# Router logits moved into the merge, the token table by one-hot matmuls, and a negative maximum in one instruction

## The chip, the core and the metric

One core of a Trainium2 chip runs the whole program. Its engines work side by side and meet on semaphores: TensorE (PE, with its weight loads as PEld), VectorE (DVE), ScalarE (ACT), GpSimd (POOL) and SyncE (SP), which here only issues DMAs. The metric is the device time of one execution in microseconds, as the median of the runs.

## The reference, cut to what matters

The kernel computes one block of a streaming encoder on 2048 tokens of width 1024, in fp32:

```
h = rmsnorm(x);  proj = h @ w_in
ya = sliding_window_attention(proj) @ w_o_a        # 8 heads, 2 key/value heads, sinks
yb = chunk_attention(proj, rel_bias) @ w_o_b       # 8 heads, 9 chunks of 64 keys
  scores = q k^T / 8 + bias;  probs = softmax(scores)
x  = x + (gate_a * ya + gate_b * yb) @ w_out
h2 = rmsnorm(x)
g_logits = h2 @ w_rg + b_rg (4 groups);  e_logits = h2 @ w_re + b_re (32 experts)
group = argmax(g_logits);  two best of the 8 experts in it, weights p_group * softmax(top 2)
x  = x + sum over the two of weight * (silu(h2 @ Wg[e]) * (h2 @ Wu[e])) @ Wd[e]
out = rmsnorm(x)
```

## The kernel before

The program is a row of stages. Each owns its on-chip memory and semaphores, and all engines meet at a barrier between two: project, attend_b (the chunked attention), attend_a (the window attention), merge, route, experts, combine. Most large matmuls are done in three passes of a reduced fp32 type (high and low parts of the operands); the router's are plain fp32.

**attend_b** works on 128 units: 4 pairs of heads, two heads in each, 16 query tiles per head. For a unit TensorE makes the scores; VectorE adds the bias and takes the maximum in one instruction with its accumulator (`biased`, L674), then a second small instruction (L680) negates the maximum (and takes in the sink, where there is one; attend_b has none); ScalarE does the exponential with that as its bias (L597); TensorE transposes the probabilities (L784), and multiplies them with the values (L802, L804). Scores are ahead of the rest by three units, maxima by two, exponentials by one.

**merge** goes over 8 blocks of 256 tokens, two token tiles (t) in each. In a block TensorE runs over eight output slabs o of the branch projections (L1426 to L1428, 24 matmuls of 256 columns each), then transposes the attention rows of the next block (`turn_att`, L1410), then makes the output projection of both token tiles (L1444, into `o_ps`). Per slab VectorE multiplies with the gates (L1364), GpSimd adds the two branches (L1301), ScalarE rounds to the high part (L1331), and VectorE makes the low part (L1376). Per token tile VectorE adds the residual (L1384), ScalarE squares and sums (L1335), a chain of tiny instructions makes the inverse root, and VectorE makes h (L1389). ScalarE's own queue stores x2 and h2 to DRAM (L1337, L1339); each engine's queue is in program order. The 16 weight slabs are loaded and split once, at the beginning.

**route** reads h2 back tile by tile, four buffers deep. TensorE transposes a tile (L1622, 8 transposes of 128 columns), ScalarE copies it out of PSUM (L1608), TensorE multiplies it with the router's weights (L1636, 8 matmuls of 36 columns, each as two instructions in the trace), VectorE adds the bias (L1674). When all 16 tiles are in, VectorE picks groups and experts for all tokens at once in a serial chain (each instruction waits for the one before), TensorE counts with two triangular and all-one matmuls (L1648, L1650), and VectorE works out for each token and each of its two experts a place in an expert-ordered list (`slot_f`). GpSimd scatters the token numbers into a table in DRAM by these places, one indirect DMA for each token tile and expert choice:

```
for t in range(NT):
    for k in range(2):
        pool.indirect_dma_start(
            out=table, out_offset=bass.IndirectOffsetOnAxis(ap=place[k][:, t:t + 1], axis=0),
            in_=ids[:, t:t + 1], in_offset=None).then_inc(scattered, 16)
pool.wait_ge(scattered, 16 * (2 * NT + 1))
pool.dma_start(tab[:], table.rearrange("(t p) a -> t (p a)", p=P)).then_inc(table_in, 16)
```

TensorE transposes what is read back (L1653), and VectorE writes it as whole numbers to `routes.token` (L1747). SyncE loads the first expert's weights behind the last h2 tile.

**experts** gathers the rows of a tile by `routes.token` with an indirect DMA, transposes them, and runs them through their expert. **combine** gathers the two results of each token and adds them.

Of the kernel before, what the change touches and what calls it, by code (L numbers as in the profile page):

```python
# [31 lines left out]
P = 128  # L32
# [340 lines left out]
def attend(nc, tag, q_rows, k_rows, v_rows, head_of, shared_kv, key_tiles, bias, sinks, ident, att, att_col, blank=None):  # L373
# [13 lines left out]
    with Stage(nc, tag) as st:  # L387
# [192 lines left out]
        def _(act):  # L580
# [72 lines left out]
        def _(dve):  # L653
# [10 lines left out]
            def biased(j, u):  # L664
# [3 lines left out]
                if u % NT == 0 and not shared_kv:  # L668
# [5 lines left out]
                dve.tensor_tensor_reduce(prob[u % 4][:, :w], s_ps[:, :w], bias_sb[hh][:, skip:], 1.0, -3e38,  # L674
                                         ALU.add, ALU.max, top[:, column(u)]).then_inc(maxed, 1)
                dve.wait_ge(maxed, j * UNITS + u + 2)
                if with_sink:
                    dve.wait_ge(const_in, CONSTS)
                floor = sink[:, ds(head_of(j, hh), 1)] if with_sink else -3e38
                dve.tensor_scalar(neg[:, column(u)], top[:, column(u)], floor, -1.0,  # L680
                                  ALU.max, ALU.mult).then_inc(neg_done, 1)
# [516 lines left out]
def merge(nc, x, att, gates, w_mix, norm_ffn, ident, x2, h2):  # L1198

    with Stage(nc, "mg") as st:  # L1200
# [46 lines left out]
        h_out = st.sem("h_out")  # L1247
# [4 lines left out]
        def _(sp):  # L1252
            sp.dma_start(g_row[:], norm_ffn.partition_broadcast(P)).then_inc(const_in, 16)
            sp.dma_start(idt[:], ident).then_inc(const_in, 16)
            def load_att(i):
                for t in range(2):
                    sp.dma_start(att_in[t][:], att[ds(i * MB + t * P, P), :]).then_inc(att_ready[t], 16)
# [34 lines left out]
            sp.wait_ge(h_out, 16 * NT + 16)  # L1292
# [12 lines left out]
        def _(act):  # L1305
            act.sem_inc(h_out, 16)
            for t in range(2):
                act.sem_inc(x2_out[t], 16)
# [13 lines left out]
            split(0)  # L1322
            att_hi(0)
            split(KD)
            with act.Fori(0, NBLK) as i:
                for o in range(KD):
# [4 lines left out]
                    act.activation(mix_hi[:, o, :], mixed[o % 2][:], ACT.Copy).then_inc(mix_hi_done, 1)  # L1331
                att_hi(i + 1)
                for t in range(2):
                    act.wait_ge(x2_done, i * 4 + 2 * t + 6)
                    act.activation(junk[:], x_t[t][:], ACT.Square, accum_out=stat[t][:, 0:1]).then_inc(ssq_done, 1)  # L1335
# [6 lines left out]
        def _(dve):  # L1342
# [27 lines left out]
            with dve.Fori(0, NBLK) as i:  # L1370
# [914 lines left out]
```

## Time and profile before

| | |
|---|---|
| median of 3 runs | 3031.63 us (3024.8 to 3031.88) |
| the profiled execution's own time | 3054.76 us |
| its span, first to last instruction | 3053.3 us |
| TensorE busy | 2597.7 us (85%) |
| VectorE busy | 1391.9 us (46%) |
| ScalarE busy | 1107.9 us (36%) |
| GpSimd busy | 693.7 us (23%) |
| mean granted clock of TensorE | 0.866 |
| moved by DMA | 507.87 MB, 166 GB/s in the mean |

Busy times are sums over the span; matmuls are pipelined, so that a busy TensorE need not be at its peak. The granted clock is the share of 2.4 GHz that TensorE got: 1.00 or 0.50, and values between are means over a stretch. In the rows a line number (L1426) is one of the kernel before, an arrow `out<-in` names the tiles, and `[1.85 <-PE ...]` is idle time ahead of the instruction and what ended it. Times are in us from the start of the span.

### The profile page before, as it was taken

Reading aid. Unit: us, or ns where it says so; the run is one execution under the profiler, and the core shown is the slowest. Engines: PE = TensorE matmul, PEld = TensorE weight load, DVE = VectorE, ACT = ScalarE, POOL = GpSimd, SP = SyncE. Lnnn points to the kernel's source line nnn. Section 1 sums busy time; section 2 is a strip of 40 time slices with the busy share of each in tenths; the row PEclk is TensorE's granted clock in tenths of the full one; section 3 lists DMA queues with packets and bytes.
Section 4 is the critical chain, followed back from the end, with each engine's and each line's share of the span. In section 5 each row is a group of like instructions: output and inputs, shape, how many; then the busy total and the mean of one; then the engine's idle time right before and its main releaser. Section 6 shows DMA issues by size and latency. Waiting matters only on the chain. (4 is left out here: it accounts for less than half of the span.)

```text
span 3053.3 us, 40640 instructions
## 1 busy us (share of the span) xinstructions
PE 2597.7 (85%) x13149; PEld 2238.3 (73%) x13150; DVE 1391.9 (46%) x2350; ACT 1107.9 (36%) x1810; POOL 693.7 (23%) x650
## 2 busy tenths in 40 slices
PE   3999999999878888498499999762999999999950
PEld 2788888888668777498488888751888888888840
DVE  7100000000067777344432333122775768697858
ACT  4111111121155555353321212112564646576632
POOL 4000044441011010243010101004332323243342
PEclk6999999999978988555599999655999999999985
DMA  3121245442233333355533333333886768798868
GB/s 132 49 82 62 89 141 161 138 158 90 75 78 80 67 70 84 85 162 197 166 117 117 131 117 131 113 112 109 300 308 220 287 253 308 252 391 329 319 242 332
DMA packets 217200, 507.87 MB, mean 166 GB/s; under 512 B 53328, under 2 KB 70736, under 8 KB 212848
## 3 DMA queue, kind: packets, MB, share of 16 engines
q1 hardware_dynamic: 179440, 380.09, 37.1%
q0 software_dynamic: 26320, 85.56, 8.1%
q10 hardware_dynamic: 11376, 41.42, 3.5%
q8 instruction: 33, 0.54, 0.1%
q14 instruction: 31, 0.25, 0.0%
HBM read 390.03 MB, written 116.97 MB: 166 GB/s over the span
## 5 line engine op out<-in xcount | busy, mean ns | idle before, releaser
L327 DVE TENSOR_TENSOR pj_w_lo<-pj_w_raw,pj_w_hi 128x1024 fp32r<-128x1024 f32 x34 | 42.6, 1255 | 662.5 <-ACT pj_w_hi L266 662.3
L354 PE MATMUL pj_bank<-pj_hT_hi,pj_w_hi 128*128 128x512 f32 x1088 | 291.8, 390 | 3.5 <-DVE pj_w_lo L327 3.5
L354 PE MATMUL pj_bank<-pj_hT_lo,pj_w_hi 128*128 128x512 f32 x1088 | 291.6, 390 | 0.0
L354 PE MATMUL pj_bank<-pj_hT_hi,pj_w_lo 128*128 128x512 f32 x1088 | 291.1, 389 | 0.0
L354 PEld LDWEIGHTS pj_bank<-pj_hT_hi,pj_w_hi 128*128 128x128 f32 x1088 | 204.7, 188 | 46.3 <-issue 3.9
L354 PEld LDWEIGHTS pj_bank<-pj_hT_lo,pj_w_hi 128*128 128x128 f32 x1088 | 204.8, 188 | 42.6
L354 PEld LDWEIGHTS pj_bank<-pj_hT_hi,pj_w_lo 128*128 128x128 f32 x1088 | 204.7, 188 | 42.5
L1847 POOL TENSOR_TENSOR ex_wd_lo<-weights_raw_d,ex_wd_hi 128x1024 fp32r<-128x1024 f32 x64 | 194.4, 3058 | 131.5 <-ACT ex_wd_hi L1872 131.5
L1937 DVE TENSOR_TENSOR ex_wd_lo<-weights_raw_d,ex_wd_hi 128x1024 fp32r<-128x1024 f32 x64 | 169.1, 2681 | 9.8 <-ACT ex_wd_hi L1872 9.8
L802 PE MATMUL b_o_ps<-b_v_st,b_pt_hi 128*128 128x128 f32 x560 | 159.4, 315 | 10.2 <-DVE b_pt_lo L686 10.2
L277 ACT ACTIVATE pj_f_out<-pj_bank 128x512 f32<-128x512 f32 x72 | 37.2, 604 | 343.5 <-PE pj_bank L354 343.5
L1426 PE MATMUL mg_y_ps<-mg_aT_hi,mg_w_hi 128*128 128x256 f32 x512 | 147.5, 288 | 9.1 <-DVE mg_gated L1364 7.0
L2002 PE MATMUL ex_g_ps<-ex_wg_hi,ex_xT_hi 128*128 128x512 f32 x360 | 143.2, 398 | 13.8 <-DVE ex_wd_lo L1937 13.8
L558 POOL TENSOR_TENSOR b_k_st<-b_k_raw,b_k_st 64x512 fp32r<-64x512 f32 x36 | 45.7, 1273 | 476.7 <-ACT b_k_st L587 476.7
L804 PE MATMUL b_o_ps<-b_v_st,b_pt_lo 128*128 128x128 f32 x560 | 153.9, 306 | 0.0
L2002 PE MATMUL ex_y_ps<-ex_wd_hi,ex_aT_hi 128*128 128x512 f32 x368 | 149.4, 406 | 1.6 <-DVE ex_aT_lo L1943 1.6
L1301 POOL TENSOR_TENSOR mg_mixed<-mg_gated 128x256 f32<-128x256 f32 x64 | 52.1, 820 | 433.0 <-DVE mg_gated L1364 433.0
L1931 DVE TENSOR_TENSOR ex_wg_lo<-weights_raw_g,ex_wg_hi 128x1024 fp32r<-128x1024 f32 x128 | 147.9, 1215 | 3.6 <-ACT ex_wg_hi L1872 3.6
L1931 DVE TENSOR_TENSOR ex_wu_lo<-weights_raw_u,ex_wu_hi 128x1024 fp32r<-128x1024 f32 x128 | 148.0, 1216 | 2.2
L1872 ACT ACTIVATE ex_wg_hi<-weights_raw_g 128x1024 fp32r<-128x1024 f32 x128 | 124.6, 1050 | 63.5 <-PEq L65 63.5
L1427 PE MATMUL mg_y_ps<-mg_aT_lo,mg_w_hi 128*128 128x256 f32 x512 | 146.5, 286 | 0.0
L1428 PE MATMUL mg_y_ps<-mg_aT_hi,mg_w_lo 128*128 128x256 f32 x512 | 146.3, 286 | 0.0
(242 smaller groups left out, 6351.2 us busy)
## 6 DMA issues: line engine op xcount, KB each, us to landing
weights_raw_g<-in_w_exp_gate_dram SPq DMA_DIRECT2D x128, 512.0 KB
weights_raw_u<-in_w_exp_up_dram SPq DMA_DIRECT2D x128, 512.0 KB
weights_raw_d<-in_w_exp_down_dram SPq DMA_DIRECT2D x128, 512.0 KB
scratch_ys<-ex_y ACTq DMA_DIRECT2D x47, 512.0 KB, 4.5
scratch_feat<-pj_f_out SPq DMA_DIRECT2D x36, 512.0 KB, 3.5
pj_w_raw<-in_w_feat_dram SPq DMA_DIRECT2D x34, 512.0 KB, 4.5
scratch_gates<-pj_f_out SPq DMA_DIRECT2D x32, 512.0 KB, 3.5
scratch_ys<-a_zeros POOLq DMA_DIRECT2D x32, 512.0 KB, 16.5
```

Source lines behind the costliest of these rows:

```text
L354: last = pe.matmul(eight[4 * p + b][:], w[p][:, k * P:(k + 1) * P], h[:, k, b * NB:(b + 1) * NB], start=(k == 0 and n == 0), stop=(k == KD ...
L802: pe.matmul(o[:, :P], pt_hi[u % 2][:, cols], v_st[hh][:, first + i, :, :].rearrange("p a d -> p (a d)"), start=(i == 0), stop=False)
L804: last = pe.matmul(o[:, :P], pt_lo[u % 2][:, cols], v_st[hh][:, first + i, :, :].rearrange("p a d -> p (a d)"), start=False, stop=(i == m ...
L1301: pool.tensor_tensor(mixed[o % 2][:], gated[o % 2][:, :MB], gated[o % 2][:, MB:], ALU.add).then_inc(mixed_done, 1)
L1426: pe.matmul(y, w_hi[:, k, cols], aT_hi[:, k, :], start=(k % 4 == 0), stop=False)
L1427: pe.matmul(y, w_hi[:, k, cols], aT_lo[:, k, :], start=False, stop=False)
L1428: last = pe.matmul(y, w_lo[:, k, cols], aT_hi[:, k, :], start=False, stop=(k % 4 == 3))
L1847: pool.tensor_tensor(wd_lo[p][:, j, :], raw.buffer[2][j][:], wd_hi[p][:, j, :], ALU.subtract).then_inc(d_lo_pool, 1)
L1872: act.activation(slabs(dst, m, j), raw.buffer[m][j][:], ACT.Copy).then_inc(done, 1)
L1931: dve.tensor_tensor(slabs(lo, m, j), raw.buffer[m][j][:], slabs(hi, m, j), ALU.subtract).then_inc(lo_done, 1)
L1937: dve.tensor_tensor(wd_lo[p][:, j, :], raw.buffer[2][j][:], wd_hi[p][:, j, :], ALU.subtract).then_inc(d_lo_dve, 1)
L2002: last = pe.matmul(out, xT_parts[x][:, k, :], w_parts[w][:, k, cols], start=(k == 0 and c == 0), stop=(k == xT_parts[2] - 1 and c == 2))
```

## The change

Three things are changed.

In attend_b the instruction with the accumulator computes -(scores + bias) and its minimum, which is the negated maximum. The second instruction goes, and ScalarE's exponential takes the scores with a scale of -1. It waits for the first instruction's semaphore. The branch with sinks stays as it was; no stage uses it.

The router's logits are made in merge. After slabs 2 and 4 of block i TensorE transposes the h of the two token tiles of block i-1 into `o_ps`, ScalarE copies them (`copy_h`), after slabs 3 and 5 TensorE multiplies them with the router's weights, and VectorE adds the bias into `routes.logit`, which now outlives the stage. Block 0 is written out ahead of the loop without this, and the last two tiles follow the loop. h has two buffers in place of one, which are two of the buffers of the raw weights; the square is written there too. Two constant loads move from route to merge.

In route the loads, transposes and matmuls of the logits are gone, and so are the table in DRAM, its clearing and the scatters. VectorE splits each place into a tile and a row, makes one-hot matrices of both (the one of tiles multiplied by the token number), and 32 matmuls of 64 columns add up `row_hot^T @ tile_hot` in PSUM, which is the table.

```diff
@@ attend: exp and biased
-                act.wait_ge(neg_done, j * UNITS + u + 1)
+                if with_sink:
+                    act.wait_ge(neg_done, j * UNITS + u + 1)
+                else:
+                    act.wait_ge(maxed, j * UNITS + u + 2)
                 act.activation(prob[u % 4][:, :w], prob[u % 4][:, :w], ACT.Exp, bias=neg[:, column(u)],
-                               accum_out=total[:, column(u)]).then_inc(exped, 1)
+                               scale=1.0 if with_sink else -1.0, accum_out=total[:, column(u)]).then_inc(exped, 1)
...
+                else:
+                    dve.tensor_tensor_reduce(prob[u % 4][:, :w], s_ps[:, :w], bias_sb[hh][:, skip:], -1.0, 3e38,
+                                             ALU.add, ALU.min, neg[:, column(u)]).then_inc(maxed, 1)
@@ merge
+H_STEPS = (2, 4)
+L_STEPS = (3, 5)
...
+        h_t = w_raw
         w_raw = w_raw + x_t
-        h_t = st.sb("h_t", [P, D])
-        junk = st.sb("junk", [P, D], BF16)
+        hT = st.sb("hT", [P, KD, P])
+        w_r = st.sb("w_r", [P, KD, LOGITS])
+        b_r = st.sb("b_r", [P, LOGITS])
...
+            sp.dma_start(w_r[:], w_router.rearrange("p (k n) -> p k n", k=KD)).then_inc(const_in, 16)
+            sp.dma_start(b_r[:], b_router.partition_broadcast(P)).then_inc(const_in, 16)
...
+            def copy_h(i, t):
+                act.wait_ge(h_turned, i * 2 + t + 1)
+                act.wait_ge(logit_mm, i * 2 + t + 1)
+                for b in range(2):
+                    last = act.activation(hT[:, 4 * b:4 * b + 4, :], o_ps[t][b][:].rearrange("p (k t) -> p k t", k=4),
+                                          ACT.Copy)
+                last.then_inc(hT_done, 1)
...
                     act.activation(mix_hi[:, o, :], mixed[o % 2][:], ACT.Copy).then_inc(mix_hi_done, 1)
+                    if behind and o in H_STEPS:
+                        copy_h(i - 1, H_STEPS.index(o))
...
+            def logits(i, t):
+                dve.wait_ge(logit_mm, i * 2 + t + 2)
+                dve.tensor_tensor(routes.logit[:, ds(i * 2 + t, 1), :].rearrange("p a n -> p (a n)"),
+                                  o_ps[t][0][:, :LOGITS], b_r[:], ALU.add).then_inc(logit_done, 1)
...
                     if o + 1 < KD:
                         gate(i, o + 1)
+                    if behind and o in L_STEPS:
+                        logits(i - 1, L_STEPS.index(o))
...
+            def turn_h(i, t):
+                pe.wait_ge(h_done, i * 2 + t + 3)
+                for k in range(KD):
+                    last = pe.transpose(o_ps[t][k // 4][:, (k % 4) * P:(k % 4 + 1) * P],
+                                        h_t[t][:, k * P:(k + 1) * P], idt[:])
+                last.then_inc(h_turned, 1)
+
+            def route_h(i, t):
+                pe.wait_ge(hT_done, i * 2 + t + 1)
+                for k in range(KD):
+                    last = pe.matmul(o_ps[t][0][:, :LOGITS], hT[:, k, :], w_r[:, k, :], start=(k == 0), stop=(k == KD - 1))
+                last.then_inc(logit_mm, 1)
...
                     last.then_inc(y_done, 1)
+                    if behind and o in H_STEPS:
+                        turn_h(i - 1, H_STEPS.index(o))
+                    if behind and o in L_STEPS:
+                        route_h(i - 1, L_STEPS.index(o))
...
+            over_block(0, False)
+            with pe.Fori(1, NBLK) as i:
+                over_block(i, True)
+            for t in range(2):
+                turn_h(NBLK - 1, t)
+                route_h(NBLK - 1, t)
@@ route, TensorE
-            pe.wait_ge(table_in, 16)
-            pe.transpose(l_ps[0][:, :MAX_TILES], tab[:], idt[:MAX_TILES, :MAX_TILES]).then_inc(table_turned, 1)
+            for k in range(2):
+                pe.wait_ge(row_hot_done, k + 1)
+                pe.wait_ge(tile_hot_done, k + 1)
+                for t in range(NT):
+                    last = pe.matmul(token_ps[:, :MAX_TILES], row_hot[k][:, t, :], tile_hot[k][:, t, :],
+                                     start=(k == 0 and t == 0), stop=(k == 1 and t == NT - 1))
+            last.then_inc(token_done, 1)
@@ route, VectorE
-                then(dve.tensor_copy(place[k][:], slot_f[:, k, :]))
...
+            then(dve.tensor_copy(slot_i[:], slot_f[:]))
+            then(dve.tensor_single_scalar(slot_i[:], slot_i[:], 7, ALU.arith_shift_right))
+            then(dve.tensor_copy(tile_f[:], slot_i[:]))
+            then(dve.scalar_tensor_tensor(row_f[:], tile_f[:], -float(P), slot_f[:], ALU.mult, ALU.add))
+            dve.wait_ge(const_in, 48)
+            for k in range(2):
+                dve.tensor_tensor(row_hot[k][:], place_row[:].unsqueeze(1).broadcast_to([P, NT, P]),
+                                  over(row_f[:, k, :], P), ALU.is_equal).then_inc(row_hot_done, 1)
+                then(dve.tensor_tensor(tile_is[k][:], place_row[:, :MAX_TILES].unsqueeze(1).broadcast_to(
+                    [P, NT, MAX_TILES]), over(tile_f[:, k, :], MAX_TILES), ALU.is_equal))
+                dve.tensor_tensor(tile_hot[k][:], tile_is[k][:], over(ids[:], MAX_TILES),
+                                  ALU.mult).then_inc(tile_hot_done, 1)
             then(dve.memset(routes.token[:, MAX_TILES:], 0))
-            then(dve.tensor_copy(routes.token[:, :MAX_TILES], l_ps[0][:, :MAX_TILES]))
+            dve.wait_ge(token_done, 1)
+            then(dve.tensor_copy(routes.token[:, :MAX_TILES], token_ps[:, :MAX_TILES]))
```

## Rows read from the trace of the kernel before

**Rows 1.** Busy time by stage: us, then engine busy (count), granted clock, DMA share, GB/s.

```profile
855.00:1260.00 405.00, 344.10 (x2252) 316.12 (x2252) 304.02 (x832) 222.40 (x464) 40.81 (x32) 0.82 0.30 68
1512.00:1940.00 428.00, 393.69 (x2432) 355.34 (x2432) 151.85 (x296) 92.31 (x167) 52.13 (x64) 0.95 0.36 122
1952.00:2032.00 80.00, 76.92 (x369) 76.77 (x367) 4.66 (x32) 17.69 (x32) 0.00 (x0) 0.50 0.44 156
2120.00:2950.00 830.00, 822.55 (x3808) 669.83 (x3808) 619.69 (x584) 483.35 (x573) 246.93 (x153) 1.00 0.79 288
```

**Rows 2.** Timeline at the hand-over from merge to route: start, length, instruction.

```profile
1938.41 0.34 ACTq L1339 DMA_DIRECT2D scratch_h<-mg_h_t  x1
...
1942.11 0.34 SPq L1566 DMA_DIRECT2D rt_w_r<-in_w_router_dram  x1
```

**Rows 3.** Timeline of VectorE in route.

```profile
2029.40 0.53 DVE L1677 MEMSET rt_prio<- 128x16 f32 x4
2055.07 0.17 DVE L1743 TENSOR_SCALAR routes_slot<-rt_slot_f 128x16 uint32<-128x16 f32 x1
2100.36 0.06 DVE L1746 MEMSET routes_token<- 128x2 uint32 x1 [45.11 <-PE rt_l_ps L1653]
2102.26 0.48 DVE L1967 MEMSET ex_a<- 128x512 f32 x1 [1.59 <-PEq L65]
```

**Rows 4.** Timeline of GpSimd in route, the first of 32 scatters.

```profile
2056.19 1.04 POOL L1596 DMA_INDIRECT scratch_table<-rt_ids,rt_place  x1 [112.86 <-DVEq L1744]
```

**Rows 5.** Timeline of TensorE in route, one token tile of sixteen.

```profile
1955.12 1.95 PE L1622 MATMUL rt_t_ps<-rt_idt,rt_h_in 128*128 128x128 f32 x8
1956.86 3.47 PE L1636 MATMUL rt_l_ps<-rt_w_r,rt_hT 128*128 128x36 f32 x16
1960.14 1.95 PE L1622 MATMUL rt_t_ps<-rt_idt,rt_h_in 128*128 128x128 f32 x8
```

**Rows 6.** Timeline of TensorE in experts, eight transposes at the full clock.

```profile
2136.96 1.03 PE L2017 MATMUL ex_x_ps<-ex_idt,ex_x_in 128*128 128x128 f32 x8
2137.75 0.48 PE L2002 MATMUL ex_y_ps<-ex_wd_hi,ex_aT_hi 128*128 128x512 f32 x1
```

**Rows 7.** Groups of instructions by line: busy us, mean ns, idle before.

```profile
L1931 DVE TENSOR_TENSOR ex_wg_lo<-weights_raw_g,ex_wg_hi 128x1024 fp32r<-128x1024 f32 x128 | 147.9, 1215 | 3.6 <-ACT ex_wg_hi L1872 3.6
L1937 DVE TENSOR_TENSOR ex_wd_lo<-weights_raw_d,ex_wd_hi 128x1024 fp32r<-128x1024 f32 x64 | 169.1, 2681 | 9.8 <-ACT ex_wd_hi L1872 9.8
L1608 ACT ACTIVATE rt_hT<-rt_t_ps 128x512 f32<-128x512 f32 x32 | 17.4, 594 | 69.9 <-PE rt_t_ps L1622 69.9
```

**Rows 8.** Timeline of TensorE in the window attention, 66 columns.

```profile
1304.80 0.40 PE L1171 MATMUL a_o_ps<-a_v_st,a_pt_hi 128*128 128x66 f32 x1
1305.01 0.40 PE L1172 MATMUL a_o_ps<-a_v_st,a_pt_hi 128*128 128x66 f32 x1
```

**Rows 9.** Merge: timeline of VectorE and TensorE, then a 10 us window.

```profile
1799.88 0.69 DVE L1364 TENSOR_TENSOR mg_gated<-mg_y_ps,mg_g_in 128x512 f32<-128x512 f32 x1 [1.85 <-PE mg_y_ps L1428]
1802.76 0.69 DVE L1364 TENSOR_TENSOR mg_gated<-mg_y_ps,mg_g_in 128x512 f32<-128x512 f32 x1 [1.85 <-PE mg_y_ps L1428]
...
1806.07 1.71 PE L1410 MATMUL mg_t_ps<-mg_idt,mg_att_in 128*128 128x128 f32 x8 [2.48 <-DVE mg_aT_lo L1356]
...
1800.00:1810.00 10.00, 7.52 (x45) 6.61 (x44) 5.03 (x9) 3.00 (x6) 1.68 (x2) 0.83 0.40 137
```

**Rows 10.** Chunked attention: timeline, TensorE's waits, one 6 us window.

```profile
1057.44 0.15 DVE L680 TENSOR_SCALAR b_neg<-b_top 128x1 f32<-128x1 f32 x1
...
1057.62 0.83 ACT L597 ACTIVATE b_prob<-b_prob,b_neg 128x640 f32<-128x640 f32 x1 [1.24 <-DVE b_neg L680]
...
PE b_s_ps L767 <- DVE b_top L674: 15.7, 20, 1.5
PE b_pt_ps L784 <- ACT b_prob L597: 14.4, 9, 2.1
...
1048.00:1054.00 6.00, 4.08 (x33) 3.41 (x32) 4.11 (x12) 2.46 (x7) 0.00 (x0) 1.00 0.00 0
```

More of the change, by code:

```diff
@@ L1195, with __init__, merge @@
 OUT_SLABS = 16
-def merge(nc, x, att, gates, w_mix, norm_ffn, ident, x2, h2):
+GROUPS = 4
+PER_GROUP = 8
+EXPERTS = GROUPS * PER_GROUP
+LOGITS = GROUPS + EXPERTS
+MAX_TILES = 2 * SEQ // P + EXPERTS
+BIG = 3e38
+class Routes:
+    def __init__(self, st):
+        self.slot = [st.sb(f"slot{k}", [P, NT], U32) for k in range(2)]
+        self.weight = [st.sb(f"weight{k}", [P, NT]) for k in range(2)]
+        self.logit = st.sb("logit", [P, NT, LOGITS])
+        self.token = st.sb("token", [P, MAX_TILES + 2], U32)
+        self.first = st.sb("first", [1, EXPERTS], I32)
+        self.last = st.sb("last", [1, EXPERTS], I32)
+H_STEPS = (2, 4)
+L_STEPS = (3, 5)
+def merge(nc, x, att, gates, w_mix, norm_ffn, w_router, b_router, ident, x2, h2, routes):
     with Stage(nc, "mg") as st:
@@ L1246, in merge @@
         x2_out = [st.sem(f"x2_out{p}") for p in range(2)]
-        h_out = st.sem("h_out")
+        h_out = [st.sem(f"h_out{p}") for p in range(2)]
+        h_turned, hT_done = st.sem("h_turned"), st.sem("hT_done")
+        logit_mm, logit_done = st.sem("logit_mm"), st.sem("logit_done")
         block = st.block()
@@ L1369, in _, with over_block @@
             split(KD)
-            with dve.Fori(0, NBLK) as i:
+            def over_block(i, behind):
                 gate(i, 0)
@@ L1386, in _ @@
                     inverse_rms(dve, stat[t], i * 2 + t, root_done, rstd_done)
-                    dve.wait_ge(h_out, (i * 2 + t) * 16 + 16)
-                    dve.scalar_tensor_tensor(h_t[:], x_t[t][:], stat[t][:, 4:5], g_row[:],
+                    dve.scalar_tensor_tensor(h_t[t][:], x_t[t][:], stat[t][:, 4:5], g_row[:],
                                              ALU.mult, ALU.mult).then_inc(h_done, 1)
+            over_block(0, False)
+            with dve.Fori(1, NBLK) as i:
+                over_block(i, True)
+            for t in range(2):
+                logits(NBLK - 1, t)
         @block.tensor
@@ L1416, in _, with over_block @@
             pe.wait_ge(w_lo_done, KD)
-            with pe.Fori(0, NBLK) as i:
+            def turn_h(i, t):
[9 more added lines that the diff above has]
+                last.then_inc(logit_mm, 1)
+            def over_block(i, behind):
                 pe.wait_ge(a_lo_done, i * 4 + 6)
@@ L1446, in _ @@
                     last.then_inc(out_done, 1)
[L1450 to L1455 removed]
+            over_block(0, False)
+            with pe.Fori(1, NBLK) as i:
+                over_block(i, True)
+            for t in range(2):
+                turn_h(NBLK - 1, t)
+                route_h(NBLK - 1, t)
 FRONT = 2
@@ L1483, in load_weights, with route @@
             "a p n -> (a p) n")).then_inc(raw.ready[m][j], 16)
-class Routes:
-    def __init__(self, st):
-        self.slot = [st.sb(f"slot{k}", [P, NT], U32) for k in range(2)]
-        self.weight = [st.sb(f"weight{k}", [P, NT]) for k in range(2)]
-        self.token = st.sb("token", [P, MAX_TILES + 2], U32)
-        self.first = st.sb("first", [1, EXPERTS], I32)
-        self.last = st.sb("last", [1, EXPERTS], I32)
-def route(nc, h2, w_router, b_router, ident, strict_upper, token_ids, table, routes, weights, raw):
-    with Stage(nc, "rt") as st:
-        h_in = [st.sb(f"h_in{p}", [P, D]) for p in range(4)]
-        hT = [st.sb(f"hT{p}", [P, KD, P]) for p in range(2)]
-        w_r = st.sb("w_r", [P, KD, LOGITS])
-        b_r = st.sb("b_r", [P, LOGITS])
-        idt = st.sb("idt", [P, P])
+def route(nc, strict_upper, token_ids, places, routes, weights, raw):
+    with Stage(nc, "rt") as st:
         upper = st.sb("upper", [P, P])
@@ L1554, in route @@
         slot_f = st.sb("slot_f", [P, 2, NT])
-        place = [st.sb(f"place{k}", [P, NT], U32) for k in range(2)]
         cnt_i = st.sb("cnt_i", [P, EXPERTS], I32)
@@ L1616, in _ @@
         def _(pe):
[L1617 to L1644 removed]
+            pe.wait_ge(const_in, 48)
+            pe.wait_ge(zeroed, 1)
             pe.wait_ge(count_asked, 1)
@@ L1667, in over @@
                 return ap.unsqueeze(2).broadcast_to([P, NT, m])
-            dve.wait_ge(const_in, 80)
-            with dve.Fori(0, NT // 2) as i:
-                for p in range(2):
-                    dve.wait_ge(logit_mm, i * 2 + p + 1)
-                    hold(dve, held)
-                    dve.tensor_tensor(logit[:, ds(i * 2 + p, 1), :].rearrange("p a n -> p (a n)"),
-                                      l_ps[p][:, :LOGITS], b_r[:], ALU.add).then_inc(logit_done, 1)
             for g in range(GROUPS):
@@ L2251, in encoder_block @@
             raw = Raw(wt)
-            route(nc, h2, w_router, b_router, ident, strict_upper, token_ids, table, routes, weights, raw)
+            route(nc, strict_upper, token_ids, places, routes, weights, raw)
             experts(nc, h2, weights, raw, ident, ys, routes)
```

137 lines of the change are left out of this document (41 added, 96 removed).

## Prediction

> **What bounds the kernel now.** I read the busy times by stage first [rows 1]. They say which of the stages, which run one after the other with a barrier between, is bound by what. In experts TensorE is busy 822.6 of 830 us at a granted clock of 1.00 (2.4 GHz), in merge 393.7 of 428 at 0.95. In the first 80 us of route it is busy 76.9 us at 0.50, which is 1.2 GHz. The chunked attention leaves it 61 us idle of 405, at 0.82. The chain that ended last reaches only over combine, which the change doesn't touch. So each stage is to be read by itself, and the stages add up.
>
> Then the timelines of route. Route opens at 1942.1 [rows 2]. VectorE gets to its first routing instruction at 2029.4, when all sixteen tiles of logits are in, and has the slots at 2055.24. Then it waits 45.1 us until 2100.36 [rows 3] for 32 scatters that GpSimd issues one after the other from 2056.2 on [rows 4], their landing, the reading back, and one transpose. Experts opens at about 2102.1. So 87.3 us go into logits, 25.8 into routing arithmetic and 45.1 into the table, with no other stage beside them.
>
> **Logits: what goes.** In the changed kernel VectorE starts its routing about 0.2 us after route opens. That removes 87.3 - 0.2 = 87.1 us, with the h2 loads (16 of 512 KB), the transposes, the copies and the matmuls of route.
>
> **Logits: what comes into merge.** Per token tile TensorE gets eight transposes (T) and eight fp32 matmuls of 36 columns (R), which the trace shows as 16 passes. At the half clock T takes 1956.86 - 1955.12 = 1.74 us from start to start and R 1960.14 - 1956.86 = 3.28 us [rows 5]. At the full clock T takes 2137.75 - 2136.96 = 0.79 us [rows 6], less than half. No row shows R at the full clock. It can't be under half of 3.28, if all of it goes with the clock, nor over 3.28. T is the nearest row and shrinks fully, so I take 1.64. A tile costs 0.79 + 1.64 = 2.43 us.
>
> Fourteen of the sixteen tiles go into the loop over output slabs of blocks 1 to 7. VectorE's gated products there start every 2.88 us (1799.88, 1802.76), each directly behind TensorE, which is never idle between [rows 9]. The only recurring gap of a block is the 2.48 us in its second batch of transposes, where nothing is inserted. So nothing hides these: 14 x 2.43 = 34.0 us. If R doesn't shrink, 14 x 4.07 = 57.0 us. If half the idle time in that gap could take something up, 9 us less.
>
> Do the new waits stall? T of tile 1 waits for h, which ends some 5 us after a block's last output matmul, and three slabs (8.6 us) come first. ScalarE copies after its slab copy of step 2 or 4. Two copies of 0.594 us [rows 7] end about 3.3 us after that slab's matmuls; TensorE has T and the next slab (0.79 + 2.88 = 3.67 us) to do before R. The margin is small, 0.4 us, and if it is gone each R is late by what is missing, under 0.5 us each or 7 us in all. VectorE's bias add (0.2 us a tile) stands in 1.85 us of its own idle time per slab [rows 9]. GpSimd, which waits for VectorE's residual of an earlier slab, has more idle time than that. The h2 and x2 stores stay on ScalarE's queue as they were. The larger Square output replaces an equally long one. All these I take at nothing.
>
> The last two tiles have no cover. ScalarE issues the last h2 store at 1938.41 [rows 2] and only then copies. The chain is copy 1.1, R 3.28, T 1.74, copy 1.1, R 3.28, add 0.2 and some 0.5 for hand-overs, 11.2 us, at the half clock because TensorE has been idle for over 5 us by then. That is 1949.6. A change of stage takes 1.5 us (the token write begins at 2100.36 and takes 0.3, VectorE's next stage starts at 2102.26, SP's just before [rows 3]). Route opens at 1951.1 in place of 1942.1: 9.0 us, and 4 if the clock stays up.
>
> Merge also gets two constant loads on SP's queue ahead of the attention rows and weight slabs, for which TensorE waits at its start. An issue takes 0.34 us [rows 2]; with their bytes I put 1.0 us, between 0 and 2. Route has fewer constant loads, hidden before and after.
>
> Sum for the logits: -87.1 + 34.0 + 9.0 + 1.0 = -43.1 us.
>
> **The table.** Removed: the 45.1 us wait, and two small casts, 0.4 us. Added on VectorE: four small instructions, 0.2 each with the hop, 0.8. Then for each k a compare of 2048 elements, one of 1024 and a product of 1024, all serial. Nearest is the fp32 subtract of 1024, 1.215 us when VectorE works alone and 2.681 us (L1937) when GpSimd works beside it [rows 7]. GpSimd is idle here, so 2 x 4 x 1.215 = 9.7 us; the bounds are 7.3 (if the 2048 cost as 1024) and 21.4. TensorE's first 16 matmuls run while VectorE makes the second set. The other 16 come after it. Nearest are 66-column matmuls at the half clock, 0.213 us apart [rows 8]: 3.4 us, and 0.2 to hand over. New time 14.1 us. Sum: -45.1 - 0.4 + 14.1 = -31.4 us.
>
> Expert 0's weights were loaded under the logits; that cover is gone. They are now issued behind three small loads when route opens, 12 x 512 KB = 6.3 MB. At the 288 GB/s of experts [rows 1] this is 22 us, with the issue about 27. They are wanted at 25.8 + 13.7 + 1.5 = 41 us. So nothing, with 14 us to spare.
>
> **The chunked attention.** A unit loses one tiny VectorE instruction between the maximum and the exponential. It starts at 1057.44 and the exponential at 1057.62 [rows 10]: 0.18 us of latency per unit, and about 0.11 of VectorE. There are 4 x 32 units. If each were on the path, 128 x 0.18 = 23 us. But TensorE waits for the maximum 20 times and for the exponential 9 times [rows 10], the other units run at TensorE's pace, and at the half clock it is later still. 29 x 0.18 = 5.2, and with a few waits that run through other instructions I take 6. The bounds are 0 and 23. The negation by a scale of -1 rides in instructions that are there anyway: nothing.
>
> **Sum.** -43.1 - 31.4 - 6 = -80.5 us. The profiled execution took 3054.8 us (span 3053.3), so 2974.3. The median of the runs is 3031.6, that is 0.9924 of it: **2952 us**.
>
> **A rule weighed against the trace.** In route TensorE was 96% busy with T and R and stayed at 0.50 for 80 us [rows 1]. In merge the full clock falls after eight transposes and a 2.48 us wait: the window from 1800 shows 0.83 [rows 9]. The Trainium skill (TensorE: Matmul & The Clock Gate, Part 4: PE-mode transpose) says that the full clock doesn't engage for transposes. This speaks against placing T and R in merge, and the route rows agree with it. By the rule alone each insertion would be at the half clock, 14 x 5.02 = 70.3 us. Against it speaks that experts has eight transposes in every step and shows 1.00 over 830 us [rows 1], and that the attention held 1.00 over a window in which TensorE was busy only 4.08 of 6 us [rows 10]. T and R stand 2.88 us of dense matmuls apart. So I hold to the full clock.
>
> **Rivals.**
> *The clock falls at the insertions only* (0.13): T and R at half-clock prices, 70.3 in place of 34.0, +36 us, so 2988. For it speaks route's 0.50, against it experts.
> *The clock falls over the loop, and the kernel gets slower* (0.04): from the first T on, five slabs and two tiles at half speed, (14.4 + 4.9) x 7 = 135 us more, so 2974.3 + 135 = 3109, 3086 on the scale of the median. It decides from 80.5 / 7 = 11.5 us of full-clock work per block that runs at half. Merge's own loop holds 1.00 outside its transposes, which speaks against it.
> *The negation was on the path in most units* (0.12): up to 23 in place of 6, and a clock that then falls less often, so some 2935. VectorE is busy 304 of 405 us there [rows 1], which speaks for some of it.
> *The one-hots or the weights come late* (0.07): 21.4 in place of 9.7 eats up most of 12 us, late weights as much again: 2964 to 2976. GpSimd's idleness speaks against it.
> My forecast has 0.64, with a range of its own from 2940 to 2962.
>
> **Range and chances.** Down to 2930 the attention's bound is in it; up to 2982 R without shrinking (+23), late copies (+7) or one-hots at 21 us, and most of the first rival. Within 0.3% is what a measurement can't tell from no change. Faster 0.95 (all but the slower rival, with a rest for mishaps), same 0.01, slower 0.04.
>
> **What the new profile would show.** Merge longer by about 35 us between its first and last block, with each block but the first 4.9 us longer, and at a granted clock near 0.95; R at about 1.64 us. Route from opening to closing about 40 us in place of 158. No wait of VectorE over 5 us in it. The exponentials of the chunked attention 0.18 us nearer to their maxima, and that stage 6 us shorter. Experts and combine as before. It is wrong if merge's clock is under 0.9, if R takes over 2.5 us in merge, if TensorE waits for the copy before R, or if ScalarE waits for expert 0's weights.

## The result, and the profile after

The changed kernel took 2988.11 us, the median of four runs (2983.15 to 2996.55), against 3031.52 us for the kernel before on the same chip (four runs, 3024.8 to 3031.88): a ratio of 0.9859, with a 95% interval from 0.9833 to 0.9886. It is 43 us faster. The prediction had 2952 us, between 2930 and 2982. Medians here are over all executions of a kernel, while ratios leave out those more than 1.5% above its fastest.

The profiled execution of the changed kernel took 2983.15 us, with a span of 2981.3 where the one before had 3053.3. First the busy time by stage of the changed kernel, with the columns of [rows 1]; the third line is 10 us of merge's loop.

```profile
855.00:1260.00 405.00, 344.58 (x2252) 316.03 (x2252) 286.27 (x704) 219.48 (x464) 40.87 (x32) 0.82 0.30 68
1512.00:1988.00 476.00, 437.88 (x2816) 398.91 (x2816) 153.53 (x312) 89.69 (x184) 53.59 (x64) 0.96 0.33 110
1770.00:1780.00 10.00, 7.52 (x55) 6.76 (x54) 5.15 (x10) 3.00 (x6) 1.78 (x2) 1.00 0.33 115
2050.00:2850.00 800.00, 798.60 (x3698) 650.72 (x3699) 604.06 (x570) 476.84 (x565) 238.08 (x148) 1.00 0.81 296
```

Merge is longer but keeps its mean clock: 0.96, where [rows 1] has 0.95. The third line lies around the attention transposes of one block, where [rows 9] has 0.83. Experts is as it was at 1.00. In the attention VectorE is busy 18 us less, TensorE and its clock are the same. The timeline of TensorE in merge shows T, the slab behind it and R:

```profile
1753.15 1.03 PE L1495 MATMUL mg_o_ps<-mg_idt,mg_w_raw 128*128 128x128 f32 x8
1753.94 0.36 PE L1514 MATMUL mg_y_ps<-mg_aT_hi,mg_w_hi 128*128 128x256 f32 x1
...
1757.36 1.97 PE L1502 MATMUL mg_o_ps<-mg_w_r,mg_hT 128*128 128x36 f32 x16 [0.31 <-ACT mg_hT L1364]
1759.16 0.36 PE L1514 MATMUL mg_y_ps<-mg_aT_hi,mg_w_hi 128*128 128x256 f32 x1
```

T takes 1753.94 - 1753.15 = 0.79 us and R 1759.16 - 1757.36 = 1.80, after 0.31 us of waiting for the copy. The tail of merge, behind the last output matmuls, is this (TensorE, ScalarE and the opening of route on SyncE's queue):

```profile
1969.74 1.03 PE L1495 MATMUL mg_o_ps<-mg_idt,mg_w_raw 128*128 128x128 f32 x8
...
1975.02 0.34 ACTq L1389 DMA_DIRECT2D scratch_h<-mg_w_raw  x1
1975.67 1.09 ACT L1364 ACTIVATE mg_hT<-mg_o_ps 128x512 f32<-128x512 f32 x2 [2.84 <-DVE mg_w_raw L1456]
1976.81 3.63 PE L1502 MATMUL mg_o_ps<-mg_w_r,mg_hT 128*128 128x36 f32 x16 [6.04 <-ACT mg_hT L1364]
1980.25 1.95 PE L1495 MATMUL mg_o_ps<-mg_idt,mg_w_raw 128*128 128x128 f32 x8
...
1983.37 3.63 PE L1502 MATMUL mg_o_ps<-mg_w_r,mg_hT 128*128 128x36 f32 x16 [1.18 <-ACT mg_hT L1364]
...
1988.17 0.34 SPq L1638 DMA_DIRECT2D rt_upper<-in_strict_upper_dram  x1
```

ScalarE first stores tile 15's h and only then copies tile 14, for which TensorE waits 6.04 us; then both R run at half clock. Route opens at 1988.2, 46.1 us later than in [rows 2]. VectorE's timeline in route, which stands against [rows 3]:

```profile
2014.64 2.29 DVE L1760 TENSOR_TENSOR rt_row_hot<-rt_place_row,rt_row_f 128x2048 fp32r<-128x2048 f32 x1
2016.85 1.22 DVE L1762 TENSOR_TENSOR rt_tile_is<-rt_place_row,rt_tile_f 128x1024 f32<-128x1024 f32 x1
2018.10 1.22 DVE L1764 TENSOR_TENSOR rt_tile_hot<-rt_tile_is,rt_ids 128x1024 fp32r<-128x1024 f32 x1
...
2027.77 0.23 DVE L1768 CAST routes_token<-rt_token_ps 128x64 uint32<-128x64 f32 x1 [3.84 <-PE rt_token_ps L1669]
2029.55 0.48 DVE L1988 MEMSET ex_a<- 128x512 f32 x1 [1.55 <-PEq L65]
```

The 45.11 us wait is gone. VectorE waits 3.84 us for the second sixteen one-hot matmuls, and experts opens at 2029.4. Between the two profiled executions the stages therefore account for everything: both attentions together -0.4, merge +46.5, logits in route -87.2, arithmetic and table 72.7 to 41.1, so -31.6, the rest +0.7. That is -72.0 us. But the medians differ by 43.4. So some 28 us are not in the kernel but in the two executions that were profiled: the one of before lay 23.2 us over its median (3054.76 against 3031.52), the one of after 5.0 us under its own (2983.15 against 2988.11).

### The profile page after: what moved, and what is told of

It reads as the page before. It is cut to its first block and busy times, and to the rows that moved or that the text cites. A ratio compares the mean times of both kernels' runs of the same rounds, so it can differ in the third digit from the quotient of the medians.

```text
span 2981.3 us, 40369 instructions
## 1 busy us (share of the span) xinstructions
PE 2568.7 (86%) x13180; PEld 2208.0 (74%) x13181; DVE 1382.5 (46%) x2230; ACT 1085.3 (36%) x1795; POOL 664.4 (22%) x615
## 5 line engine op out<-in xcount | busy, mean ns | idle before, releaser
L2023 PE MATMUL ex_u_ps<-ex_wu_hi,ex_xT_hi 128*128 128x512 f32 x360 | 146.1, 406 | 0.0
```

The costliest lines, as they stand in the source:

```text
L2023: last = pe.matmul(out, xT_parts[x][:, k, :], w_parts[w][:, k, cols], start=(k == 0 and c == 0), stop=(k == xT_parts[2] - 1 and c == 2))
```

## Experiments

All ratios are to the kernel before in runs on the same chip, with a 95% interval. The kernels were run in four groups of four, each group on one chip.

**The kernel before again** (no edit).

> The kernel before, profiled again. Theory A (one stage of the kernel before is granted the full clock in most executions and was not in the profiled one of 3054.8 us): the new profile's own time lies near 3030 us, all of the 25 us missing lies in one stage, whose granted clock is higher than it was (the first 80 us of route, then at 0.50, or the chunked attention, then at 0.82); stages without TensorE are the same to 1 us. Theory B (the profiled execution of the kernel before is slow because it is profiled): the new profile lies near 3055 us again, with every stage as long as it was, and the median of the unprofiled runs near 3031 us.

3035.34 us, ratio 0.9998 (0.9971 to 1.0024). Its profile has a span of 3027.0 and shows a different route. First the timeline of TensorE there, then 40 us of it as a window (columns of [rows 1]):

```profile
1957.79 3.65 PE L1622 MATMUL rt_t_ps<-rt_idt,rt_h_in 128*128 128x128 f32 x16 [15.89 <-DMA rt_h_in<-scratch_h]
1961.23 2.29 PE L1636 MATMUL rt_l_ps<-rt_w_r,rt_hT 128*128 128x36 f32 x16
1963.35 1.07 PE L1622 MATMUL rt_t_ps<-rt_idt,rt_h_in 128*128 128x128 f32 x8
1964.26 1.87 PE L1636 MATMUL rt_l_ps<-rt_w_r,rt_hT 128*128 128x36 f32 x16
1965.97 1.07 PE L1622 MATMUL rt_t_ps<-rt_idt,rt_h_in 128*128 128x128 f32 x8
```

```profile
1960.00:2000.00 40.00, 40.00 (x360) 40.00 (x358) 2.74 (x14) 17.60 (x33) 0.00 (x0) 0.97 0.71 240
```

A tile takes 1965.97 - 1963.35 = 2.62 us (T 0.91, R 1.71), where [rows 5] has 5.02. Route opens at 1950.8 and VectorE starts its routing at 2002.4: the logits take 51.6 us, not 87.3. The same instructions run at 2.4 GHz here and at 1.2 GHz in the execution behind [rows 5]. The stretch isn't the whole difference between the two profiles, as theory A wanted: the chunked attention ended 8.6 us later here (at 1269.0 and 1260.4), so that the spans differ by 26 us and not by 36. Over all executions of the kernel before in this study, 120 of them, the median is 3032.3, and 5 took more than 3050 us; the execution that the prediction was read from (3054.76) is one of the five.

**The changed kernel again, four times in all** (no edit; the first is the result above).

> The changed kernel, profiled again. Theory A: its executions spread over 2983 to 2997 us with the granted clock of the chunked attention or of merge, route stays at 41 us, and its profile lies at its median, 2988 us, to 8 us. Theory B: the profile is some 25 us above the median of the runs, as the one of the kernel before was.

> The changed kernel as it is, on the same chip as the others of this group, so that they can be compared with it. Theory: 0.987 to 0.991 of the kernel before, as in its first two measurements (0.9859, 0.9907), with the whole difference between these in how many executions of the kernel before have their logits at the half clock and in the attention's length.

> The changed kernel, beside the one with its negation undone. Theory A: 6 us below that one. Theory B: the same as that one. Both: ratio to the kernel before 0.984 to 0.991.

0.9907 (0.987 to 0.9944), 0.9841 (0.9814 to 0.9869) and 0.9881 (0.9845 to 0.9917). With 0.9859 the mean of the four is 0.9872, 39 us. Not every expectation held: the second group's runs took 2997 to 3010 us, where up to 2997 was expected, and the third ratio lies below its 0.987 to 0.991. No profile was 25 us above its median, so profiling itself isn't what lengthens an execution. The chunked attention ends (SyncE issues the last store of its output) at 1260.1, 1272.2, 1253.2 and 1258.2 us in the four profiles. Behind it merge takes 503.8 to 507.3 us and everything from experts on 951.1 to 951.9.

**The negation alone, in the kernel before.**

```diff
-                dve.tensor_tensor_reduce(prob[u % 4][:, :w], s_ps[:, :w], bias_sb[hh][:, skip:], 1.0, -3e38,
-                                         ALU.add, ALU.max, top[:, column(u)]).then_inc(maxed, 1)
...
+                    dve.tensor_tensor_reduce(prob[u % 4][:, :w], s_ps[:, :w], bias_sb[hh][:, skip:], -1.0, 3e38,
+                                             ALU.add, ALU.min, neg[:, column(u)]).then_inc(maxed, 1)
```

> The kernel before with the negated maximum in one instruction and nothing else. As predicted: 6 us faster, between 0 and 23. Theory C (the trace after shows the chunked attention as long as before): under 1 us, because TensorE sets the pace of the stage and only the last of its waits gets shorter; ratio within 0.3% of 1.

> The kernel before with the single-instruction negation alone, a second time. Theory A: ratio 0.998, as in its first measurement (0.9984, interval 0.9963 to 1.0005), stage end near 1264 us. Theory B: ratio 1.000.

0.9984 (0.9963 to 1.0005) and 0.9989 (0.996 to 1.0017). Neither interval leaves out 1. The centres stand for 5 and 3 us, where 6 us would be 0.998.

**The negation undone, in the changed kernel.**

```diff
+                dve.wait_ge(maxed, j * UNITS + u + 2)
...
+                dve.tensor_scalar(neg[:, column(u)], top[:, column(u)], floor, -1.0,
+                                  ALU.max, ALU.mult).then_inc(neg_done, 1)
```

> The changed kernel with the two-instruction negation put back. Theory A (the single instruction is worth the predicted 6 us): 6 us over the changed kernel, ratio to the kernel before 0.990 where the changed kernel has 0.988, stage end near 1273 us. Theory B (it is worth nothing): the changed kernel's ratio, within 0.1%.

> The kernel before against itself: ratio 1.000 within 0.3%, and one more profile of its attention. Theory A: stage end near 1273 us. Both: route's logits at a granted clock near 1.00, since 3 of 85 of its executions so far took over 3050 us.

0.9887 (0.9854 to 0.9921), beside 0.9881 for the changed kernel; the medians are 2995.45 and 2987.28. The kernel before against itself gave 1.0007 (0.9986 to 1.0027). The better witness is where the chunked attention ends in the profiles of this whole study, since nothing behind it can blur that. With the single instruction (eight profiles) it ends at 1264.0 us in the mean, from 1253.2 to 1273.1; with two (ten profiles) at 1274.2, from 1260.4 to 1283.7. (The four profiles of this group had 1271.3 and 1283.1 with two, 1267.8 and 1258.2 with one.) The difference is 10 us, with a standard error of 3.4 from the spread of the two groups. So the edit most likely gives something, and the predicted 6 us agrees with what was measured; the medians alone can't tell it from nothing.

**The table alone.** The one-hots and matmuls of the change, with one more constant row (`place_row`) in route:

```diff
+            sp.dma_start(place_row[:], places.partition_broadcast(P)).then_inc(const_in, 16)
-            pe.wait_ge(const_in, 80)
+            pe.wait_ge(const_in, 96)
```

> The kernel before with the token table built by one-hot matmuls and nothing else. The prediction's term: 31.4 us less, so near 3000 us, route from 160 us to 128 us. If the shortfall of the whole change lay in this part (Theory D: the one-hot route or what follows it is slower in unprofiled runs), it would give under 15 us.

3040.95 us, ratio 1.0018 (0.9992 to 1.0043): no gain. The trace shows the table's 31 us saved (from the end of the logits to experts 40.7 us) and the logits' clock lost (90.0 us from route's opening). Here are TensorE's transposes of route in it (count, shortest, median and longest in ns, first and last start), its one wait ahead of them, and a window over the logits:

```profile
L1612 PE MATMUL rt_t_ps<-rt_idt,rt_h_in x128: 418/421/454, 1962.6 to 2036.0; 128*128 128x128 f32 x128
its engine sat idle before it (us, times) until:
  DMA rt_h_in<-scratch_h: 18.0, 1
```

```profile
1970.00:2040.00 70.00, 70.00 (x337) 70.00 (x335) 2.65 (x14) 16.48 (x29) 0.00 (x0) 0.50 0.48 165
```

The load that the one-hots need stands ahead of the h tiles, so TensorE begins after 18.0 us of idle time, not 15.9, and stays at 0.50 throughout. Three kernels take this apart.

**Only that row, nothing of the table.** The kernel before with the diff above, and nothing reads the row.

> The kernel before, with one thing added: route loads one more constant row (128 numbers, copied to all rows) behind its five, and TensorE and VectorE wait for it too; nothing reads it. Theory (the clock of route's logits hangs on when TensorE gets its first work there: 15.7 to 15.9 us after its last work in two profiles at 1.00, 18.0 us in the table's at 0.50): TensorE starts some 2 us later, the sixteen tiles of logits run at a granted clock of 0.50, 80 us in place of 43, and the median is some 35 us over the kernel before (ratio about 1.011). Rival (the mode falls at random, and the load costs only itself): 0 to 2 us more, ratio 1.000.

3070.73 us, ratio 1.0139 (1.0101 to 1.0177): 39 us slower for a load of 128 numbers.

```profile
L1624 PE MATMUL rt_t_ps<-rt_idt,rt_h_in x128: 417/421/454, 1975.0 to 2048.4; 128*128 128x128 f32 x128
...
  DMA rt_h_in<-scratch_h: 18.3, 1
```

**The table alone, its row loaded behind the h tiles.**

```diff
             for p in range(4):
                 sp.dma_start(h_in[p][:], h2[p * P:(p + 1) * P, :]).then_inc(h_ready[p], 16)
...
+            sp.dma_start(place_row[:], places.partition_broadcast(P)).then_inc(row_in, 16)
```

> The kernel before with the table by one-hot matmuls alone, but with the constant row of the one-hots loaded behind the sixteen h tiles, on a semaphore of its own, so that TensorE's first work in route waits for the same five loads as before. Theory (the extra load ahead of TensorE's first work put the logits at the half clock and so ate up the table's gain): logits at 1.00, tile pitch 2.6 us, route about 31 us shorter than that of the kernel before with logits at 1.00, median 31 us lower, ratio about 0.990. Rival 1 (the logits' clock doesn't hang on that load): as the table alone, ratio 1.00. Rival 2 (the one-hots and their matmuls cost as much as the scatters): logits at 1.00 and ratio 1.00.

3002.39 us, ratio 0.9904 (0.9868 to 0.9941): 29 us faster, which has the table's 31.4 us within its interval. The logits take 51.5 us in its profile and the stretch behind them 40.6.

```profile
L1613 PE MATMUL rt_t_ps<-rt_idt,rt_h_in x128: 272/273/445, 1965.3 to 2005.4; 128*128 128x128 f32 x128
...
  DMA rt_h_in<-scratch_h: 16.1, 1
```

**Only that row, and work for TensorE ahead of the logits.**

```diff
+            pe.wait_ge(zeroed, 2)
+            for _ in range(20):
+                pe.matmul(c_ps[0][:].rearrange("p t e -> p (t e)")[:, :P], ones[:], ones[:], start=True, stop=True)
             pe.wait_ge(const_in, 96)
```

> The kernel before with the additional constant row, which had put route's logits at a granted clock of 0.50, and besides 20 fp32 matmuls of 128 columns on the all-one matrix, ahead of TensorE's wait for the constants; their result is not used. Theory (what TensorE did before its first transposes sets the clock of the stretch): with work in place of the idle time before them the logits run at 1.00 again, 2.6 us a tile, and the median is 35 us below that of the kernel with the row alone, near the kernel before. Rival (the stretch's clock hangs on the extra load itself, or on chance): 5.0 us a tile and ratio 1.014 as with the row alone.

3032.71 us, ratio 1.0002 (0.9981 to 1.0022); nine of its ten runs took 3015 to 3039 us, one 3074. TensorE's timeline shows the added work, 9.3 and 2.0 us of idle time around it in place of 18 in one piece, and T at the pace of the full clock from the first tiles on:

```profile
1954.86 6.47 PE L1625 MATMUL rt_c_ps<-rt_ones 128*128 128x128 f32 x40 [9.31 <-POOL rt_ones L1592]
1963.36 2.29 PE L1630 MATMUL rt_t_ps<-rt_idt,rt_h_in 128*128 128x128 f32 x16 [2.03 <-DMA rt_h_in<-scratch_h]
1965.68 1.97 PE L1644 MATMUL rt_l_ps<-rt_w_r,rt_hT 128*128 128x36 f32 x16
1967.48 1.07 PE L1630 MATMUL rt_t_ps<-rt_idt,rt_h_in 128*128 128x128 f32 x8
```

The load is the same as in the kernel that lost 39 us. So it isn't the load, but what TensorE did before its first transposes. The one run of 3074 us shows that the work makes the full clock likely, not certain.

**Three such rows.**

> The kernel before with three additional constant rows in route in place of one, nothing else. Theory A (the longer TensorE is idle before its first transposes, the surer the half clock): 5.0 us a tile, ratio 1.014 or somewhat more. Theory B (it is where the first work falls, not how long the idle time is; one profile at 0.50 had 15.14 us idle, two at 1.00 had 15.7 and 15.9): the logits can be at 1.00 again, 2.6 us a tile and ratio near 1.002.

The median of its ten runs is 3068.79 us, near that with one row. Its ratio, 1.0075 (1.0038 to 1.0112), is formed without its four longest runs and so says less here than the median. Its profile has 20.9 us of idle time and transposes at 421 ns, the half clock. But its fastest runs took 3025.99 and 3040.53 us, as the kernel before with its logits at the full clock; they have no profile, so their clock is inferred from their time. Neither theory holds alone: long idle time makes the half clock likely, not certain, and a short one (15.14 us in the execution behind [rows 5]) doesn't exclude it.

**The logits' move alone.** The changed kernel with scatters and two-instruction negation put back.

> The changed kernel with the scatters for the table and the two-instruction negation put back, so that only the logits' move to merge is left. Theory (route's logits take about 51 us in most executions of the kernel before, at the full clock, and the insertions cost 46): 5 us lower than the kernel before, ratio about 0.998. Rival (they take 87 us there, as in the one profiled execution that the prediction was read from): 43 us lower, ratio about 0.986.

3033.04 us, ratio 1.0006 (0.9981 to 1.003). The largest edit of the three, which the prediction had at -43.1 us, moves nothing that can be measured. Its profile has merge at 506.1 us, where the kernel before has 454.2 to 457.4.

**A shorter tail.** ScalarE's copy of tile 14 ahead of its wait for tile 15's h:

```diff
                     act.dma_start(x2[ds(i * MB + t * P, P), :], x_t[t][:]).then_inc(x2_out[t], 16)
+                    if end and t == 1:
+                        copy_h(i, 0)
                     act.wait_ge(h_done, i * 2 + t + 3)
```

> The changed kernel with merge's last block written out, and in it ScalarE's copy of tile 14's transposed h placed ahead of its wait for tile 15's h, so that TensorE's router matmuls of tile 14 no longer wait behind tile 15's store. Theory (that wait of 6.04 us is on the path, the rest of the tail is not shortened): route opens about 5 us earlier, ratio about 0.998 of the changed kernel, median near 2990 where the kernel before has 3032. Rival (the time comes back at tile 15, whose transposes and matmuls are at the half clock either way): 0 to 2 us.

0.9904 (0.9873 to 0.9936), which is no lower than the changed kernel's mean of 0.9872; the changed kernel itself wasn't run on this chip, so that only the trace can tell. From the start of tile 14's T to the opening of route it takes 15.8 us where the changed kernel takes 18.4: 2.6 us, not 5, since the copy still stood behind ScalarE's square of tile 15. The second version puts it ahead of that too, and fills TensorE's waits, with `fill(n)` for n matmuls of 512 columns into `y_ps`:

```diff
+            turn_h(NBLK - 1, 0)
+            fill(4)
+            route_h(NBLK - 1, 0)
+            fill(9)
+            turn_h(NBLK - 1, 1)
+            fill(4)
+            route_h(NBLK - 1, 1)
```

> The changed kernel with merge's last block written out: ScalarE copies tile 14's transposed h ahead of its square of tile 15, and TensorE does 4, 9 and 4 matmuls of 512 columns, whose results are not used, between the tail's transposes and router matmuls. Theory (6 us of the tail are tile 14's late copy and 4 us the half clock after idle time): route opens 5 to 9 us earlier than in the changed kernel, the tail's router matmuls take 1.7 us in place of 3.3, ratio about 0.997 of the changed kernel. Rival (the tail's end is set by tile 15's h alone, or the extra matmuls stand in the way): under 3 us.

```profile
1979.24 1.03 PE L1497 MATMUL mg_o_ps<-mg_idt,mg_w_raw 128*128 128x128 f32 x8
1980.03 1.17 PE L1549 MATMUL mg_y_ps<-mg_w_hi 128*128 128x512 f32 x4
1981.45 1.98 PE L1504 MATMUL mg_o_ps<-mg_w_r,mg_hT 128*128 128x36 f32 x16 [0.25 <-ACT mg_hT L1364]
1983.26 2.32 PE L1549 MATMUL mg_y_ps<-mg_w_hi 128*128 128x512 f32 x9
1985.42 1.03 PE L1497 MATMUL mg_o_ps<-mg_idt,mg_w_raw 128*128 128x128 f32 x8
...
1987.63 1.98 PE L1504 MATMUL mg_o_ps<-mg_w_r,mg_hT 128*128 128x36 f32 x16 [0.25 <-ACT mg_hT L1364]
1990.78 0.34 SPq L1649 DMA_DIRECT2D rt_upper<-in_strict_upper_dram  x1
```

The tail is 1990.78 - 1979.24 = 11.5 us, 6.9 less. The median is 2980.55 us, ratio 0.9829 (0.9802 to 0.9857), the lowest of all; beside 0.9841 (2982.76 us) for the changed kernel on the same chip the time alone doesn't separate the two, the trace does.

## Why the prediction was wrong, point by point

**The step that failed** is the first term of the sum, "That removes 87.3 - 0.2 = 87.1 us". The mechanism was right and the size was not: in an ordinary execution the move removes 51.6 - 0.2 = 51.4 us, shown by the kernel before's own second profile (and its third has 51.2 for the logits). The 87.3 is what the stage costs at 1.2 GHz throughout, which by their time some 5 of 120 executions can have had; of the three that were profiled, one had it. With 51.4 in place of 87.1 the sum is -44.8 us; from the median of 3031.6 that gives 2986.8, and 2988.1 was measured. That they agree so closely is in part luck, as merge cost more than foretold and the attention's share is uncertain. The logits' move alone is then -51.4 + 46.5 = -4.9 us. Over all profiles merge grew by 48.4 (505.1 in the mean of six with the insertions and the tail unchanged, 456.7 of ten without), which makes it -3.0. The measured 1.0006 (0.9981 to 1.003) allows for either and for nothing; -43.1 it rules out. Why the profiled execution had its logits at the half clock stays open.

**A warning stood in the numbers.** The profiled execution took 23 us more than the median. I spread that evenly over the kernel (times 0.9924), which took 0.6 us off the gain. But 36 us more than usual lay in one stage, the very one that the change removes, set off in part by an attention that ended at 1260.4 where its mean is 1274. The rivals asked whether the clock would fall in the new place, or where other terms could slip; none asked whether it was low in the old place by accident.

**Merge.** T was right (0.79). R took 1.80 and 1.70 us for the two tiles of a block, for 1.64: it doesn't quite halve, in route neither (1.71). TensorE waited 10.5 us for the copies, 7.2 of them in the tail and 3.3 in the loop. The 3.3, 0.3 to 0.9 us a block, had been priced at nothing because of a margin of 0.4 us that wasn't there, and a wait for the copy before R was one of the prediction's own signs of being wrong. The seven blocks take 36.8 us more, where 34.0 was foretold, and merge 46.5 where 44.0 was. T, R and the waits add up to 38.9; some of it came back through the clock. Before, windows of 10 us show the clock falling behind the attention transposes in all eight blocks (as in [rows 9]); in the changed kernel that is so in four of the eight, and once it fell behind the first T and R, at 1588. A block with such a fall is 57.2 to 57.7 us long, one without 55.4 to 55.9 (before: 51.4, with it). The tail was put together rightly, half clock included: from the last h store to the opening of route 13.2 us (1975.02 to 1988.17), for 12.7 foretold.

**The rule on transposes.** The Trainium skill (TensorE: Matmul & The Clock Gate, Part 4: PE-mode transpose) says that the full clock doesn't engage for them. The prediction held against it for merge, and merge's 0.96 and T's 0.79 us there bear that out. But it took route's 0.50 as agreeing with the rule, and there the trace of the second profile disagrees: 0.97 over 40 us of nothing but T and R. No rival was right either; the first (2988 us) has the measured time by luck and the wrong cause, as the insertions ran at the full clock: T took 0.79 us, and the one fall behind one of them (0.54 and 0.60 in the 4 us from 1588 on) cost at most 2 us by the length of its block (57.7 against 55.4 to 55.9).

**The table** was right to 0.2 us (31.6 for 31.4), with every part of it near: 2.29 us for 2048 elements where 2.43 was taken, 1.22 for 1024, and 3.6 us for sixteen matmuls where 3.4 was. It is worth 29 us by itself, but only if its constant row doesn't stand ahead of the logits. In the changed kernel no logits are left in route to be slowed: the move, worth nothing measurable by itself, makes the table's gain safe wherever the row is loaded. Loading the row behind the h tiles does that too, with one line: 0.9904 against 0.9872 for all three edits.

**The attention.** The exponential starts 0.11 us after the read-out of VectorE's instruction that makes its bias, as this timeline of the changed kernel shows:

```profile
1060.55 0.08 DVE L685 DVE_READ_ACCUMULATOR2_ANT b_neg<- 128x1 f32 x1
...
1060.66 0.83 ACT L600 ACTIVATE b_prob<-b_prob,b_neg 128x640 f32<-128x640 f32 x1 [0.21 <-DVE b_neg L685]
```

Before, the exponential started at 1057.62 [rows 10], 0.30 us after the read-out in VectorE's timeline there, so it came 0.19 us nearer, as foretold (0.18):

```profile
1057.32 0.08 DVE L674 DVE_READ_ACCUMULATOR2_ANT b_top<- 128x1 f32 x1
```

Its 6 us can't be seen between the two first profiles (1260.4 and 1260.1), nor by one median. Over eighteen profiles it is 10, give or take 3.4. That this comes through TensorE's clock, as the stage's length does, is argued only.

**Expert 0's weights** came in time: ScalarE starts rounding them with the stage, at 2029.4. Experts and combine stayed as they were to 0.7 us.

## What to carry to other kernels

Before a stage's time in one profile is taken as what removing it is worth, compare the profiled execution with the median; where it is longer, look for the stage that ran at 1.2 GHz although TensorE was busy, and price the removal at both clocks. Keep loads that are wanted late out of the queue ahead of a TensorE stage's first work, or give TensorE some work to do meanwhile. An edit that gives nothing alone can protect another one's gain; look for a cheaper way to do the same, as the later load was here.

## What the runs showed of the hardware

A stream of transposes and small fp32 matmuls can run for its whole length at either clock. With the same instructions and TensorE busy without a gap, 70 us were at 0.50 in the table's kernel and 32 us at 1.00 where work had gone before:

```profile
1968.00:2000.00 32.00, 32.00 (x297) 32.00 (x295) 2.44 (x13) 13.07 (x25) 0.00 (x0) 1.00 0.70 225
```

TensorE's idle time ahead of it was 15.5 to 16.1 us in five profiles with 1.00 (and 2.0 in this one), and 18.0, 18.3 and 20.9 us in three with 0.50, but also 15.14 in the fourth with 0.50. The Trainium skill (TensorE: Matmul & The Clock Gate, Part 1: The HAM clock gate) lets a busy TensorE rise to the full clock; the 80 us of [rows 1] at 96% busy and 0.50 don't agree. What decides it is left open: the idle time changes the odds, and work in its place changed them back, but the short idle time at the half clock has no explanation here. The odds themselves are clear: with one row more all four runs took 3065 to 3082 us, without it 5 of 120 took over 3050.

The chunked attention is of the same kind, in pieces. For the same 50 us of it, the kernel with the additional row, whose attention ended at 1283.7, and the changed kernel, whose ended at 1260.1, show:

```profile
1150.00:1200.00 50.00, 46.12 (x269) 43.13 (x267) 34.32 (x96) 24.57 (x51) 2.54 (x2) 0.69 0.31 70
```

```profile
1150.00:1200.00 50.00, 43.13 (x287) 39.25 (x286) 36.22 (x93) 27.46 (x58) 5.10 (x4) 0.85 0.31 71
```

At 0.69 TensorE gets through 269 matmuls, at 0.85 through 287. That part of the program is the same in both but for the negation, and the stage's end varies by 23 us among profiles of kernels with two instructions. Merge varies by 3.5 us among profiles of kernels without the insertions and the stages from experts on by 2, so the chunked attention is the main noise of this kernel wherever the logits are at the full clock, and sets what a median of a few runs can tell.
